# Norm weights loaded as rows and turned by one transpose, earlier loads of two token tiles, weight splits moved behind the next norm, own buffers for the sample states, and other orders of first uses

### What is the reference?

```python
def layer(x, mem_k, mem_v, past_k, past_v, S0, ...):
    h = rmsnorm(x, norm_x)
    proj = h @ w_in                      # 1024 -> 7696 columns
    (aq, ak, av, az, gq, gk, gv, gz, gr, mq, mz, gl) = split(proj)
    # A: differential attention, 4 heads, two softmax maps each, ALiBi, causal
    ua = (rmsnorm(diff_attention(norm(aq), k_all, v_all), g_oa) * c * silu(az)) @ w_branch[0]
    # B: gated linear attention, a recurrence in chunks that starts from the state S0
    ob, S = gla_chunked(gq, gk, gv, log_a, S0, chunk)
    ub = (rmsnorm(ob, g_ob) * silu(gz)) @ w_branch[1]
    # M: cross attention into 256 memory tokens
    um = (softmax(norm(mq) @ mem_k.T) @ mem_v * silu(mz)) @ w_branch[2]
    merged = sigmoid(g_a) * ua + sigmoid(g_b) * ub + sigmoid(g_m) * um
    return x + merged @ w_o, new_k, new_v, S
```

### Which lines change?

- The norm weights are loaded as 16 rows of 128 values (`gain_rows`), transposed by PE in one instruction and copied by DVE into one tile `gains`. The identity and these rows are issued ahead of the memory weights.
- Tiles 2 and 3 of x get buffers of their own (`x_early`); tile 2 is issued ahead of the constants and of the weights of q, v and k, tile 3 ahead of those of k. The constants follow tile 2, `g_km` first among them.
- `high_projection` and `low_projection` move to the jobs mk1 and v0: on ACT behind `row_stat` of the next tile, on DVE behind `x_normed` of the next tile and ahead of the job's norm and of `x_evict`. The small constants are scaled behind mv0, and DVE's wait for all constants goes ahead of the multiplication with `g_km` in mk0.
- In stage Z the wait for `back_in` and the clearing of `St[0]` go behind the first two jobs' evictions.
- Each sample state has a buffer of its own (`state[b]`): six lie in parts of `dk`, `qz`, `kz` that the samples don't use, two in `St`. The loads wait only for the last prompt use of these, not for stores.
- The transposes of the last Q rows and their copy go behind the first job of PB; `m_scores(0)` waits for the rows before them.
- An O job waits only for those chunks that hold its rows.

```diff
+        x_early = [at(19456 + 1024 * i, [D]) for i in range(2)]
+        x_buf = lambda t: x_early[t - 2] if t in (2, 3) else x_in[t % 2]
+        state = [at(GT + 768 * x + 256 * y, [2, P]) for x in (1, 2, 3) for y in (1, 2)] + [St[2], St[0]]
...
             def load_x(t):
                 src, n = TILES[t]
                 if t >= 2:
-                    sp.wait_ge(xn_done, t - 1)
-                sp.dma_start(x_in[t % 2][0:n, :], src).then_inc(x_loaded[t % 2], 16)
+                    sp.wait_ge(x_loaded[t % 2], 16 * (t // 2))
+                if t >= 4:
+                    sp.wait_ge(xn_done, t - 3 if t < 6 else t - 1)
+                sp.dma_start(x_buf(t)[0:n, :], src).then_inc(x_loaded[t % 2], 16)
...
             load_x(0)
+            sp.dma_start(ident[:, :], tab["ident"]).then_inc(first_in, 16)
+            for i, g in enumerate((norm_mem, norm_x)):
+                sp.dma_start(gain_rows[KD * i:KD * (i + 1), :], g[0].rearrange("(k p) -> k p", p=P)).then_inc(first_in, 16)
             load_mem_half(0)
-            sp.dma_start(ident[:, :], tab["ident"]).then_inc(first_in, 16)
             load_mem_half(1)
-            with nc.allow_non_contiguous_dma(reason="gains as columns, 4 K elements in all"):
-                sp.dma_start(gmem[:, :], norm_mem[0].rearrange("(k p) -> p k", p=P)).then_inc(first_in, 16)
-                sp.dma_start(gx[:, :], norm_x[0].rearrange("(k p) -> p k", p=P)).then_inc(first_in, 16)
             load_x(1)
             load_mem_w(1)
+            load_x(2)
+            sp.dma_start(gkm_row[:, :], g_km[0].partition_broadcast(P)).then_inc(consts_in, 16)
...
             for i, c in ((0, C_AQ), (2, C_AV), (1, C_AK)):
+                if i == 1:
+                    load_x(3)
...
+                if b == 0:
+                    sp.wait_ge(lv_ready, 3 * PT)
+                elif b == 2:
+                    sp.wait_ge(at_full, 3 * PT)
+                elif b == 6:
                     sp.wait_ge(o_full, PT)
-                else:
-                    sp.wait_ge(st_out[x], 16 * (b // 3 + (x == 1)))
-                sp.dma_start(St[x], state_gla[0, b].rearrange("(k e) d v -> (e d) k v", e=2))\
+                if b >= 3:
+                    sp.wait_ge(st_in[x], 16 * (b // 3))
+                sp.dma_start(state[b], state_gla[0, b].rearrange("(k e) d v -> (e d) k v", e=2))\
...
-                    pe.wait_ge(madd_done, 2 * 3 * KD)
+                    pe.wait_ge(madd_done, 2 * 3 * KD - sum(1 for c0, _ in CH[1:] if r * P + rows <= c0))
...
             pe.wait_ge(first_in, 48)
+            nc.tensor.transpose(sc_all[:, 2, 0:2 * KD], gain_rows[0:2 * KD, :], ident[0:2 * KD, 0:2 * KD]).then_inc(gains_full, 1)
             x_transposes(0)
...
-            norm_transposes(STAGE["Q"][-1])
-            pe.wait_ge(tr_free, TRN["norm", STAGE["Q"][-1]] + 1)
+            pe.wait_ge(tr_free, TRN["norm", STAGE["Q"][-2]] + 1)
             pe.wait_ge(mk_in, 32)
             m_scores(0)
             for i in range(PT):
                 jobs = STAGE["PB"][3 * i:3 * i + 3]
                 heavy(jobs[0])
+                if i == 0:
+                    norm_transposes(STAGE["Q"][-1])
...
-                if n == NJ[0]:
+                if n in (MK_JOBS[1], V_JOBS[0]):
+                    high_projection((MK_JOBS[1], V_JOBS[0]).index(n))
+                if n == V_JOBS[0] + 1:
                     act.wait_ge(consts_ready, 1)
                 heavy(n)
                 if n - 1 in NJ:
                     norm_evict(n - 1)
-                if kind == "mv":
-                    high_projection(r)
...
+                        if n == NJ[0]:
+                            dve.wait_ge(consts_in, 16 * N_CONSTS)
...
             x_normed(0)
-            dve.wait_ge(first_in, 48)
+            dve.wait_ge(gains_full, 1)
+            settle(nc.vector.tensor_copy(gains[:, :], sc_all[:, 2, 0:2 * KD]))
             x_evict(0)
 
-            dve.wait_ge(consts_in, 16 * N_CONSTS)
...
                 if nxt:
                     x_normed(t + 1)
+                if n in (MK_JOBS[1], V_JOBS[0]):
+                    low_projection((MK_JOBS[1], V_JOBS[0]).index(n))
                 heavy(n)
                 if nxt:
                     x_evict(t + 1)
-                if kind == "mv":
-                    low_projection(r)
+                if n == MK_JOBS[0] + 1:
+                    constants()
...
-            dve.wait_ge(back_in, 16)
-            nc.vector.memset(St[0], 0.0).then_inc(st_zero, 1)
             attended_scaled(0)
             attended_scaled(1)
             for x, n in enumerate(STAGE["Z"]):
                 tiles = attended_tiles(x)
+                if x == AT_FIRST:
+                    dve.wait_ge(back_in, 16)
+                    nc.vector.memset(St[0], 0.0).then_inc(st_zero, 1)
```

More of the change, by code:

```diff
@@ L708, in _ @@
                 pool.wait_ge(bst_ready, b + 1)
-                pool.dma_start(gla_sample[0, b].rearrange("(k e) d v -> (e d) k v", e=2), St[(2 + b) % 3])\
+                pool.dma_start(gla_sample[0, b].rearrange("(k e) d v -> (e d) k v", e=2), state[b])\
                     .then_inc(st_out[(2 + b) % 3], 16)
@@ L1399, in _ @@
                         o = NS_TOK * k + QB * b
-                        last = nc.tensor.matmul(sc_all[:, y, o:o + QB], St[(2 + b) % 3][p, k, :],
+                        last = nc.tensor.matmul(sc_all[:, y, o:o + QB], state[b][p, k, :],
                                                 qe[PT % 2][p, k, QB * b:QB * (b + 1)], start=False,
@@ L1590, in row_stat @@
                     act.wait_ge(xn_done, t)
-                settle(nc.scalar.activation(junk[0:n, :], x_in[t % 2][0:n, :], ACT.Square,
+                settle(nc.scalar.activation(junk[0:n, :], x_buf(t)[0:n, :], ACT.Square,
                                             accum_out=rstat[0:n, 0:1]))
@@ L1928, in _ @@
                 branch(jobs[0])
+                if i == 0:
+                    norm_evict(STAGE["Q"][-1])
                 m_evict(i, 0)
@@ L2464, in _ @@
                 dve.wait_ge(st_in[(2 + b) % 3], 16 * (b // 3 + 1))
-                state_step(St[(2 + b) % 3], St[(2 + b) % 3], decay_column(PT, b), 2 + b % 2, bst_ready)
+                state_step(state[b], state[b], decay_column(PT, b), 2 + b % 2, bst_ready)
                 if b == 4:
```

34 lines of the change are left out of this document (17 added, 17 removed).

### What does the profiler show before the change?

The page is one execution under the profiler, slowest core; times in us unless marked ns, Lnnn a source line. Parts: engine busy times, 40 slices in busy tenths (PEclk is TensorE's granted clock), DMA queues, the critical chain, the costliest instruction groups (busy, mean ns, idle before and its releaser), DMA issues. The chain is left out here.

```text
span 1389.0 us, 19365 instructions
## 1 busy us (share of the span) xinstructions
PE 1318.5 (95%) x7684; PEld 1084.9 (78%) x7684; DVE 554.6 (40%) x1187; ACT 411.5 (30%) x968; POOL 192.6 (14%) x236
## 2 busy tenths in 40 slices
PE   5799998999989799999999999999999999999998
PEld 2366666877767576988878879879999989998586
DVE  2523433454444412566675335334433333222321
ACT  1423322455454424133232222333232222112110
POOL 0011112212110000111121110002222221111000
PEclk9999999999999999999999999999999999999999
DMA  9422114411201602221212152001245455110122
GB/s 315 151 83 91 46 53 136 129 58 37 70 29 34 236 33 61 100 99 45 68 49 63 48 168 63 24 17 56 67 141 161 149 177 214 46 46 31 61 101 66
DMA packets 98042, 125.80 MB, mean 91 GB/s; under 512 B 9970, under 2 KB 69042, under 8 KB 97442
## 3 DMA queue, kind: packets, MB, share of 16 engines
q1 hardware_dynamic: 87986, 94.52, 21.4%
q0 software_dynamic: 9968, 30.06, 6.3%
HBM read 95.06 MB, written 29.49 MB: 90 GB/s over the span
## 5 line engine op out<-in xcount | busy, mean ns | idle before, releaser
L994 PE MATMUL heavy<-h_hi,wg_lo 128*128 128x364 f32 (+1 forms) x936 | 308.4, 330 | 0.0
L994 PEld LDWEIGHTS heavy<-h_hi,wg_lo 128*128 128x128 f32 x936 | 177.2, 189 | 0.0
L1575 ACT ACTIVATE arena<-heavy 128x364 f32<-128x364 f32 (+1 forms) x108 | 51.0, 473 | 395.8 <-PE heavy L994 395.7
L992 PE MATMUL heavy<-h_hi,wz_hi 128*128 128x364 f32 (+1 forms) x360 | 124.2, 345 | 3.1 <-DVE arena L2038 2.8
L2058 DVE SCALAR_TENSOR_TENSOR arena<-arena,heavy 128x364 f32<-128x364 f32 (+1 forms) x72 | 38.3, 532 | 211.6 <-PE heavy L994 149.4
L993 PE MATMUL heavy<-h_lo,wz_hi 128*128 128x364 f32 (+1 forms) x360 | 119.1, 331 | 0.0
L992 PE MATMUL heavy<-h_hi,wg_spare 128*128 128x364 f32 (+1 forms) x288 | 98.8, 343 | 0.0
L1041 PE MATMUL heavy<-arena 128*128 128x512 f32 (+1 forms) x208 | 96.7, 620 | 1.9 <-DVE arena L2088 1.9
L993 PE MATMUL heavy<-h_lo,wg_spare 128*128 128x364 f32 (+1 forms) x288 | 95.0, 330 | 0.0
L992 PEld LDWEIGHTS heavy<-h_hi,wz_hi 128*128 128x128 f32 x360 | 68.4, 190 | 18.2 <-issue 14.0
L2193 DVE CUSTOM_DVE_ANT_0 arena<-arena,scores 128x128 f32<-128x128 f32 (+7 forms) x64 | 45.7, 752 | 88.7 <-PE scores L1145 88.6
(11 more groups left out here) (317 smaller groups left out, 2724.3 us busy)
## 6 DMA issues: line engine op xcount, KB each, us to landing
arena<-w_in SPq DMA_DIRECT2D x40, 512.0 KB, 4.0
arena<-w_in SPq DMA_DIRECT2D x5, 2048.0 KB, 9.7
arena<-x_prompt SPq DMA_DIRECT2D x16, 512.0 KB, 4.5
arena<-w_branch SPq DMA_DIRECT2D x24, 256.0 KB, 4.4
kept<-arena POOLq DMA_DIRECT2D x32, 182.0 KB, 2.2
out<-arena POOLq DMA_DIRECT2D x20, 256.0 KB, 2.3
h_kept<-x_hi POOLq DMA_DIRECT2D x16, 256.0 KB, 3.2
arena<-cache_k_a SPq DMA_DIRECT2D x16, 256.0 KB, 3.1
```

Of the source, the lines that this page charges most:

```text
L992: nc.tensor.matmul(out, a_hi, b_hi, start=first and x == 0, stop=False)
L994: last = nc.tensor.matmul(out, a_lo, b_hi, start=False, stop=final and x == len(terms) - 1)
L1575: out = nc.scalar.activation(tanh[m % 2][:, 0:cw], bank[:, 0:cw], ACT.Tanh, scale=0.5)
```

### What were the times without the change?

| | us |
|---|---|
| median of 3 runs | 1394.39 |
| lowest, highest | 1391.78, 1397.62 |
| the profiled execution: its time | 1391.08 |
| the profiled execution: span of the trace | 1389.0 |
| PE busy in the span | 1318.5 |
| granted clock of PE, mean | 0.986 |

### What happened to the run time?

The edit saved 1.6% of the run time.

The median of four runs after the change is 1371.47 us (1368.7 to 1372.02), against 1393.09 of before beside them: ratio 0.9838, 95% interval 0.9821 to 0.9855, or 21.6 us less (forecast: 25.4 less than 1394.39). The profiled execution took 1371.23 with a span of 1369.1; that of before had 1391.08 and 1389.0, so 19.9 lie between the two traces.

What follows compares the result with a forecast made beforehand. PE was taken as the bound, busy 1318.5 of 1389.0 us, so only its waits and low-clock time could shrink. Terms of 11.5 + 3.2 + 4.8 + 4.1 + 1.7 = 25.3 us off the median 1394.39 gave 1369, range 1362 to 1380.

Steps and rivals of the forecast that it cites:

- the clock fell at one of the remaining waits: Rival: PE's clock falls where a wait remains, as at the 1.87 us before the scores; 1371 to 1376, chance 0.24.
- signs that the prediction named for being wrong: mk0 bound by its weights, v0 bound by tile 2's multiplication, or granted clocks under 1 behind the remaining waits.
- Term 1: The first 67 us: four steps gain 11.5 us together, bounds 9.5 and 12.
- (b): Start, tile 1's transposes: DVE no longer waits for the last constant before scaling tile 1; 1.9 us gained.
- (c): Start, mv1: tile 2 issued earlier ends the wait for it and the low clock behind; 4.0 + 1.7 us gained.
- (d): Start, between v0 and v1: nothing gained, v1 still 11.9 us behind v0 after a wait of about 3.9.
- (a): Start, mk0: norm weights as rows let mk0 start at 10.2, bounds 10.05 and 11.6; 3.9 us gained.
- Term 2: Start of stage Z: PE's wait falls to 0.5 and the clock stays up; 3.2 us gained, bounds 1.5 and 3.3.
- Term 3: Last sample states: no late state, faster groups and no low clock behind; 4.8 us gained, bounds 2.6 and 5.3.
- clock falls all the same: Lower bound at the sample states: the late state's wait goes but the low clock stays; 2.6 us gained.
- Term 4: End of stage Q: one wait of 1.87 us before the scores, clock staying up; 4.1 us gained, bounds 1.2 and 4.1.
- Term 5: Start of stage O: the first output job no longer waits for POOL's last addition; 1.7 us gained, bounds 0 and 1.7.

Runs made afterwards that it cites:

- start-alone kernel: The kernel after with stage Z, sample states, end of Q and stage O undone, only the new start kept: 1378.78 us, ratio 0.9870 to before.

### Why the prediction came out as it did

The time (1371.5) lies 2.5 us above the forecast and inside the range, 1362 to 1380. Of the cases, not the likeliest happened but the second: the clock fell at one of the remaining waits, for which the prediction had 1372.

That the time came so near that case is in part luck. Its price for the fall at the scores was 2.9, and in after this fall cost 1.6. Against the sum of 25.3 the first two profiles are 5.4 short: 2.0 at the scores, 1.7 in the start, 1.5 at the samples and 0.8 in attention, less 0.6 gained at O. Two of the signs that the prediction named for being wrong were there: mk0 was bound by its weights, and granted clocks behind remaining waits stayed under 1.

- **Term 1, 11.5.** Measured between the first profiles 9.8 (q0 65.72 against 75.53), between the second ones 14.0 (63.65 against 77.61), above its upper bound of 12, since in the second profile of before the clock fell once more in the start. Steps (b), (c) and (d) came as worked out: no wait ahead of tile 1, none ahead of mv1, full clock there, and v1 11.66 behind v0 (forecast 11.9). In the second profile mk1 (27.50), v0 (42.55) and v1 (54.22) are within 0.8 us of the forecast 27.7, 43.1 and 55.0. Mis-sized was (a): mk0 at 12.73 and 10.76, not 10.2, bound by the landing of the memory halves. The sum named that condition and put 10.6 + 1 as its upper bound, then took the lower end "since the loads beside it are gone". In the seven profiles with after's order of the first loads and nothing held back mk0 stood at 10.7 to 13.0. The loads behind the halves were not what set it: with all of them held back it still was 12.55. What failed is the reason for the lower end. With the first half right behind tile 0 the second half landed at 10.6 and 10.8 beside the single-element loads (before) and at 10.5 to 10.7 without them, so these loads had cost it next to nothing. The later issue, which the prediction put at 1 us, cost 1.1 on average (11.8 in nine profiles) and up to 2.4.
- **Term 2, 3.2.** Measured 3.1 to 3.2 (90.13 and 90.03 to 86.96); the wait is 0.42 (forecast 0.5), the clock stays at 1.00. Half of the price, the clock, hung on chance: in the start-alone kernel 2.12 us of wait left the clock up, and Z undone cost only 88.64 - 86.96 = 1.7.
- **Term 3, 4.8.** Measured 3.3 to 3.5 (32.08 and 32.25 to 28.79). No wait for a state is left. The term that was too large is the clock: the forecast laid all of it (0.88 + 1.3) on the late state, but 1.7 us of it stay without any wait. The lower bound, 2.6 with "clock falls all the same", was the nearer reading.
- **Term 4, 4.1.** Measured 2.0 to 2.1. The wait was 1.86 (forecast 1.87), so the order on PE and ACT was read rightly. The step that failed is the choice between two ends by one row: "1.94 left the clock up" was one case among several. The second profile of before has 2.34 in the same place and a low clock, the start-alone kernel has 2.12 at Z and a full one, and behind 1.86 at the scores the clock fell seven times of eight. So a single row could not tell which way 1.87 goes, and the length of the wait alone doesn't tell it either. By the Trainium skill ("TensorE: Matmul & The Clock Gate", What's actually happening) where the gate's transitions come depends on a phase that differs from run to run; the traces agree, with 1.99 us for the scores in one profile and 3.29 in another behind the same wait.
- **Term 5, 1.7.** Measured 2.0 + 0.3, the last two rows of the table: the first output job follows the last up job at once. Where the 0.6 beyond the wait come from was not looked into.
- **What the sum did not have.** Attention, untouched, took 285.0 twice before and 282.7 to 289.3, on average 286.8, in twelve profiles with the new start. The granted clock from 450 to 470 us was 0.66 in after's first profile and 0.83 in the second:

```profile
450.00:470.00 20.00, 14.59 (x77) 10.86 (x78) 8.66 (x18) 6.21 (x11) 0.00 (x0) 0.66 0.64 214
```

Against 0.83 from 460 to 480 in before, where that work then lay, this is some 3 us lost that no step of the change explains. PE waits there for cache pages, 2.0 to 4.1 us in the fourteen profiles, and the stretch scatters from run to run. Whether the shorter start makes it worse on average stays open, since two profiles of before are too few.

Between the first profiles the account closes: 9.8 + 3.2 + 3.3 + 2.1 + 2.3 = 20.7, less 0.8 in attention, is the 19.9 of the spans. The medians differ by more, 21.6 and 23.0, and between them the start alone gained 16.7 and the other four parts only about 7. The granted clocks of the runs without a trace tell most of why. Span times what is missing to 1 is an estimate of what the low clock cost a run (the clock is recorded to 0.001, or 1.4 us). For the two profiles of before (0.986 and 0.985) it is 19 to 21 us, but for the 22 other runs of before with a recorded clock (0.977 to 0.986) it is 25.7 on average: the profiles that the terms were read from had a better clock than most. For the start alone it is 19.3, for nine runs of after 16.6. Taken off the mean spans, it leaves 1368.0, 1358.3 and 1352.3. So by this estimate the start is worth 10 us of waits and 6 of clock, the other four parts 6 of waits and 3 of clock. The sum had 9.8 and 1.7 for the start, 7.0 and 6.8 for the others: the waits were priced about right, while the start brought back more of the clock than the prediction had, and the other parts less. Where the runs of before without a trace lost it can't be read.

### What carries over to other kernels?

Price a stall and the clock behind it apart. The stall is read off the order of work and came out to 0.15 us at Z, at v1 and at the scores. The clock went either way behind waits of 1.9 to 2.1 us, and at Z and at the scores it stayed up in every profile only where the wait was cut to 0.4 or 0.8, not where it was trimmed to 1.9. A profile is one execution: compare its granted clock with that of the other runs before pricing the clock from it.

When a load is said to be late because others share the engines, hold the others back in one run and look at the DMA share in its last microseconds: one sixteenth means one engine that lags. With the others in flight, as in after, the share was 1.02 and told nothing. Small loads moved ahead of a large one put off its landing, here by 1.1 us on average, so read that landing from the DMA rows, not only from the start of its user.

And where an engine's order has a long piece of work that nobody awaits yet (the low parts of k) ahead of a short one that PE awaits, exchange the two: that alone was worth 4.4 us between v0 and q0 here.

### What did the runs show of the hardware?

- A transfer over all DMA engines ends with the slowest of them: with nothing else in flight the memory halves went at 332 to 412 GB/s from 8 to 10 us and at 27 to 31 GB/s for the 2 us after that. The second half landed at 10.7 to 13.0 us in nine profiles in which small loads went between tile 0 and the halves, at 10.5 to 10.8 in five in which the first half came right behind tile 0. Why an engine lags was not found.
- The identity (64 KB) and the 16 rows of norm weights are all there at about 5.1 us when issued ahead of the memory halves, at 8.25 when issued behind one of them on the same queue, and at 8.1 and 8.3 when issued beside them on POOL's queue.
- The clock can fall without any wait: PE was busy 20.0 of 20 us around the last sample products, and the granted clock was 0.93 and 0.90 there. It fell there in all three kernels without a wait.
- The same wait can leave the clock up or not: 1.86 us at the scores (one of eight up), 2.0 to 2.1 us at Z (one of three up).
